# Two-block transformer on one core: product stores moved to ScalarE's queue, an expert tile issued earlier, and unread identity products around the first gather

## The diff under test

The side products are kept in another place, the area of `xs`, in two halves. ScalarE issues each store on its own queue, one block behind its copies, and waits before it writes each half of `xs` until the four stores from that half have landed. Tile 8, whose buffer no longer holds the products, is issued right after tile 3, when the split weights of the side products have been read. TensorE gets 7 products of the identity with itself between the turns of `x` and the turn of the slot numbers, and 5 behind that turn, ahead of the gather. They write to `ps[5]` and nothing reads them.

```diff
+def keep_clock(pe, v, bank, n):
+    for _ in range(n):
+        pe.matmul(bank[:, 0:P], v.ident[:], v.ident[:], start=True, stop=True)
...
-        self.kept = v.nc.alloc_sbuf_tensor_at(v.name("ple_products_kept"), [P, KT, S], F32, offset=v.ring_base)
+        kept = v.nc.alloc_sbuf_tensor_at(v.name("ple_products_kept"), [P, TB, 2, S], F32, offset=v.layer_base + 64 * 1024)
+        self.kept = [kept[:, kt % TB, kt // TB, :] for kt in range(KT)]
...
-    def store(self, sp):
-        for kt in range(KT):
-            sp.wait_ge(*self.copied.ge(kt + 1))
-            sp.dma_start(self.out[:, kt * S:(kt + 1) * S], self.kept[:, kt, :]).then_inc(*self.stored.dma())
+    def store(self, act, kt):
+        act.wait_ge(*self.copied.ge(kt + 1))
+        act.dma_start(self.out[:, kt * S:(kt + 1) * S], self.kept[kt]).then_inc(*self.stored[kt // TB].dma())
...
             loads.issue(sp, loads.APART)
-            products.store(sp)
+            sp.wait_ge(*v.ring.lo_ready(products.p))
+            loads.issue(sp, 8)
             sp.wait_ge(*products.all_summed)
             for g in (9, 10):
                 loads.issue(sp, g)
-            sp.wait_ge(*products.all_stored)
-            loads.issue(sp, 8)
...
             for kt in range(KT):
                 products.keep(act, kt)
+                if kt:
+                    products.store(act, kt - 1)
+            products.store(act, KT - 1)
             act.wait_ge(*norm.rstd.ge(1))
             for n in range(8):
                 h, tb = divmod(n, TB)
                 act.wait_ge(*x_turned.ge(n + 1))
+                if tb == 0:
+                    act.wait_ge(*products.half_stored[h])
...
             for n in range(8):
                 turn(n)
+            pe.wait_ge(*t_copied.ge(1))
+            keep_clock(pe, v, v.ps[5], 7)
             pe.wait_ge(*slots.ge(1))
             for tb in range(TB):
                 last = pe.transpose(v.ps[4][:, tb * NE:(tb + 1) * NE], chosen[:, tb * P:(tb + 1) * P], v.ident[0:NE, 0:NE])
             last.then_inc(*slots_turned.inc())
+            keep_clock(pe, v, v.ps[5], 5)
```

More of the change, by code:

```diff
@@ L2321, in __init__ @@
         self.summed, self.copied = v.sig("ple_product_summed"), v.sig("ple_product_copied")
-        self.stored, self.loaded = v.sig("ple_product_stored"), v.sig("ple_product_loaded")
-        self.all_summed, self.all_copied, self.all_stored = self.summed.ge(KT), self.copied.ge(KT), self.stored.ge(16 * KT)
+        self.stored, self.loaded = [v.sig(f"ple_product_stored{i}") for i in range(2)], v.sig("ple_product_loaded")
+        self.all_summed, self.all_copied, self.half_stored = self.summed.ge(KT), self.copied.ge(KT), [s.ge(16 * TB) for s in self.stored]
         self.all_loaded = self.loaded.ge(16)
@@ L2354, in keep @@
         act.wait_ge(*self.summed.ge(kt + 1))
-        act.activation(self.kept[:, kt, :], self.banks[kt][:], ACT.Copy).then_inc(*self.copied.inc())
-    def store(self, sp):
-        for kt in range(KT):
-            sp.wait_ge(*self.copied.ge(kt + 1))
-            sp.dma_start(self.out[:, kt * S:(kt + 1) * S], self.kept[:, kt, :]).then_inc(*self.stored.dma())
+        act.activation(self.kept[kt], self.banks[kt][:], ACT.Copy).then_inc(*self.copied.inc())
+    def store(self, act, kt):
+        act.wait_ge(*self.copied.ge(kt + 1))
+        act.dma_start(self.out[:, kt * S:(kt + 1) * S], self.kept[kt]).then_inc(*self.stored[kt // TB].dma())
     def load(self, sp, dst):
-        sp.wait_ge(*self.all_stored)
+        for half in self.half_stored:
+            sp.wait_ge(*half)
         sp.dma_start(dst[:], self.out.rearrange("p (k t) -> p k t", k=KT)).then_inc(*self.loaded.dma())
```

## The program it belongs to

```python
def expert_choice_moe(h, w_router, w_gate_e, w_up_e, w_down_e):
    b, s, _ = h.shape
    cap = EC_CAPACITY * s // N_EXPERTS                      # 64 tokens for each of 16 experts
    affinity = jax.nn.softmax((h @ w_router).astype(jnp.float32), axis=-1)
    top_aff, idx = lax.top_k(jnp.swapaxes(affinity, 1, 2), cap)
    bidx = jnp.arange(b)[:, None, None]
    xe = h[bidx, idx]
    hid = jax.nn.silu(jnp.einsum('becd,edf->becf', xe, w_gate_e)) * jnp.einsum('becd,edf->becf', xe, w_up_e)
    ye = jnp.einsum('becf,efd->becd', hid, w_down_e)
    return jnp.zeros_like(h).at[bidx, idx].add(ye * top_aff[..., None].astype(ye.dtype))

for i in range(DEPTH):                                      # DEPTH = 2
    ...                                                     # mixers, merged into x
    x = x + expert_choice_moe(rms_norm(x, g_moe[i]), w_router[i], w_exp_gate[i], w_exp_up[i], w_exp_down[i])
    ple_gate = jax.nn.sigmoid(rms_norm(x, g_ple[i]) @ w_ple_gate[i])
    x = x + ple_gate * (p[i] @ w_ple[i])
```

## The kernel as it stood

| what | value |
|---|---|
| measured time, median of 3 | 3275.19 us |
| profiled execution: its time, and its span | 3273.68 us, 3271.6 us |
| TensorE busy | 3224.2 us, 99% |
| VectorE, ScalarE busy | 1709.6 us (52%), 1154.5 us (35%) |
| share of TensorE in the chain that ended last | 89% |
| expert products (line 2696), 2016 on gathered rows and 1024 on hidden ones | 443.5 us and 224.1 us |
| TensorE's wait for expert tiles before those, both layers | 5.2 us and 4.7 us |
| a store of a side product, from issue to landing, least / median / most | 2.0 / 3.3 / 5.8 us |
| first expert product, layer 1 and layer 2 | at 527.6 us and 1517.2 us |
| the `up` product before which TensorE waited last for its tile, layer 1 and layer 2 | at 936.16 us and 1926.34 us |
| ScalarE has filled all of `xs`, layer 1 | at 519.1 us |

### Its profile

One profiled execution on the slowest core, in us unless ns is written; L12 is line 12 of the kernel. 1 busy time (PEld: TensorE's weight loads), 2 busy tenths in 40 slices (PEclk: granted clock), 3 DMA queues, 4 the chain that ended last, 5 costly groups with the idle time before them and its releaser, 6 DMA issues.

```text
span 3271.6 us, 40558 instructions
## 1 busy us (share of the span) xinstructions
PE 3224.2 (99%) x16642; PEld 2307.8 (71%) x16642; DVE 1709.6 (52%) x2646; ACT 1154.5 (35%) x1803; POOL 78.8 (2%) x78
## 2 busy tenths in 40 slices
PE   8999999999999999999999999999999999999998
PEld 6778886444448778886444438777888888888887
DVE  4775742212137775653222237447666676686665
ACT  5653322000025654323010125455333355452323
POOL 0000000000000000000000000111000010010000
PEclk9999999999999999999999999999999999999999
DMA  6122268999984112268999992321322222223231
GB/s 201 47 65 81 81 249 349 427 426 427 427 353 133 60 57 80 81 251 319 419 427 427 427 396 84 117 78 54 105 99 97 97 91 65 78 90 103 91 103 65
DMA packets 277078, 623.97 MB, mean 191 GB/s; under 512 B 11216, under 2 KB 208624, under 8 KB 228000
## 3 DMA queue, kind: packets, MB, share of 16 engines
q1 hardware_dynamic: 276368, 621.06, 50.1%
q10 hardware_dynamic: 528, 0.32, 0.0%
HBM read 612.93 MB, written 8.42 MB: 190 GB/s over the span
## 4 chain that ended last, share of the span: by engine, by line
PE 89%; DVE 6%; ACT 2%; DMA 2%; issue 1%; POOL 0%; POOLq 0%; DVEq 0%; SPq 0%; ACTq 0%
PE bank L2696 19%; PE bank L546 17%; PE bank L548 16%; PE bank L547 16%; PE bank L2681 4%; DMA expert_w<-in_w_exp_down 2%; PE bank L1729 1%; DVE w_lo L208 1%; PE bank L2736 1%; PE bank L1693 1%; PE bank L2737 1%; PE bank L3114 1%; PE bank L3164 1%; PE bank L3187 1%; ACT w_hi L200 1%
## 5 line engine op out<-in xcount | busy, mean ns | idle before, releaser
L546 PE MATMUL bank<-h_hi,w_hi 128*128 128x512 f32 x1648 | 653.0, 396 | 2.0 <-DVE w_lo L208 1.8
L548 PE MATMUL bank<-h_hi,w_lo 128*128 128x512 f32 x1648 | 642.4, 390 | 0.0
L547 PE MATMUL bank<-h_lo,w_hi 128*128 128x512 f32 x1648 | 641.8, 389 | 0.0
L208 DVE TENSOR_TENSOR w_lo<-w_raw,w_hi 128x2048 fp32r<-128x2048 f32 (+3 forms) x209 | 423.9, 2028 | 141.5 <-ACT w_hi L200 140.7
L2696 PE MATMUL bank<-expert_w,gathered 128*64 128x512 f32 x2016 | 443.5, 594 | 5.2 <-DMA expert_w<-in_w_exp_up 5.2
L200 ACT ACTIVATE w_hi<-w_raw 128x2048 fp32r<-128x2048 f32 (+3 forms) x209 | 355.8, 1702 | 236.8 <-PE bank L548 200.2
L546 PEld LDWEIGHTS bank<-h_hi,w_hi 128*128 128x128 f32 x1648 | 309.5, 188 | 80.1 <-issue 13.4
L548 PEld LDWEIGHTS bank<-h_hi,w_lo 128*128 128x128 f32 x1648 | 309.3, 188 | 65.9
L547 PEld LDWEIGHTS bank<-h_lo,w_hi 128*128 128x128 f32 x1648 | 309.7, 188 | 63.5 <-issue 1.9
L2696 PEld LDWEIGHTS bank<-expert_w,gathered 128*64 128x64 f32 x2016 | 141.4, 137 | 285.2 <-issue 268.2
L2696 PE MATMUL bank<-expert_w,hidden_t 128*64 128x512 f32 x1024 | 224.1, 594 | 4.7 <-DMA expert_w<-in_w_exp_down 4.7
(11 more groups left out here) (488 smaller groups left out, 4773.2 us busy)
## 6 DMA issues: line engine op xcount, KB each, us to landing
expert_w<-in_w_exp_up SPq DMA_DIRECT2D x64, 2048.0 KB, 23.7
expert_w<-in_w_exp_gate SPq DMA_DIRECT2D x62, 2048.0 KB, 24.3
expert_w<-in_w_exp_down SPq DMA_DIRECT2D x62, 2048.0 KB, 25.5
w_raw<-in_ffn_w_up SPq DMA_DIRECT2D x44, 1024.0 KB, 4.9
w_raw<-in_w_branch_gate SPq DMA_DIRECT2D x64, 512.0 KB, 3.7
w_raw<-in_ffn_w_down SPq DMA_DIRECT2D x22, 1024.0 KB, 4.8
w_raw<-in_w_in SPq DMA_DIRECT2D x20, 1024.0 KB, 5.1
w_raw<-in_hgrn_w_in SPq DMA_DIRECT2D x16, 1024.0 KB, 5.1
```

The costliest lines, as they stand in the source:

```text
L208: dve.tensor_tensor(self.w_lo[n % 2][:, 0:e], self.raw[n % self.RAW][:, 0:e], self.w_hi[n % 2][:, 0:e].bitcast(F32), ALU.subtract).then_in ...
L546: pe.matmul(out, st[0], mv[0], start=(j == 0), stop=False)
L547: pe.matmul(out, st[0], mv[1], start=False, stop=False)
L548: last = pe.matmul(out, st[1], mv[0], start=False, stop=(j == len(g.steps) - 1))
```

## Measured

Run time stayed within half a per cent, up by 0.45%.

The changed kernel takes 3289.99 us (median of 5 runs, 3288.87 to 3295.08) against 3275.19 us: 14.8 us more, a ratio of 1.0045 with a 95% interval of 1.0033 to 1.0056. The ratio and its interval are estimated from all runs and can differ a little from the quotient of the two medians. It is slower; 3273.6 us and a range of 3270.0 to 3277.5 us had been predicted. The two profiled executions lie 3290.2 - 3271.6 = 18.6 us apart in span. They are single executions, and that difference can be placed to within 1 us.

What follows compares the result with a forecast made beforehand. Ahead of the expert pairs VectorE's picking, then slot numbers, one-hot matrix and gather on TensorE were taken as the path; behind it, weight loading. Only layer 2's gather gains: 3275.2 - 1.6 = 3273.6 us, range 3270.0 to 3277.5.

Steps and rivals of the forecast that it cites:

- how late a store may land: Second half of xs, layer 1: waits for the last store, 2.0 to 5.8 us behind issue near 515, needed only near 524.
- the way to a slower kernel: Stores beside 2 MB tiles in another queue hold up both gathers by about 3 us: 3279.6 us; slower had chance 0.06.
- The sum: Whole kernel: 3275.2 - 1.6 = 3273.6 us, the gain all from layer 2's gather, layer 1 nothing.
- The mis-sized term: TensorE ahead of the gather: identity products at 0.114 us each fill some 0.8 and 0.6 us of two idle times.
- the gather's clock: Layer 2's gather, partly at clock 0.50, falls from 9.04 to layer 1's 7.41 us, a gain of 1.6 us.
- an earlier tile 8 brings nothing: DMA ahead of the expert pairs: issuing tile 8 sooner only moves the gap forward and brings almost nothing.

## Afterwards

### Why the prediction was wrong

**The main cause.** The changed kernel is 14.8 us slower (ratio 1.0045, 1.0033 to 1.0056) because the eight stores of side products now share the DMA engines with the 2 MB expert tiles 8, 9 and 10, which SyncE issues before the stores have landed (at 497.65, 513.21 and 513.6 us in layer 1, where the stores are issued from 505.0 to 513.9 us), while ScalarE must not overwrite the kept products with `xs` until they have landed. The median store of layer 1 took 8.4 us in place of 2.4 us, and the last one 16.1 us in place of 3.0 us. So the gather of the first pair ended late, and the first expert product came 9.3 us (layer 1) and 9.9 us (layer 2) later, counted from the turn of the affinities. With only tiles 9, 10 and 8 held back until the stores had landed, and all else as in the change, the kernel took 3276.46 us against 3276.64 us for the kernel before, a ratio of 1.0001 (0.9991 to 1.0010).

**The step that failed: how late a store may land.** The prediction gave the second half of `xs` a wait for the last store "2.0 to 5.8 us behind its issue near 515 us" and called that harmless, as the half is needed near 524 us. The 2.0 to 5.8 us had been measured in SyncE's queue, where tiles 9 and 10 were issued only behind the stores and tile 8 last of all. The change took that order away. The last store of layer 1 was issued at 513.9 us and landed at 530.0 us. The duration was carried over from a schedule that the change itself undid. As the way to a slower kernel the prediction did name this mechanism, stores beside 2 MB tiles in another queue that hold up the second half of `xs`, but with about 3 us for each layer, where 9.3 and 9.9 us were lost, with 1.6 us still gained, and with a chance of 0.06 for any slower outcome.

**What was left out: the wait of the first half.** The sum had no term for it. The last of the four stores of the first half lands at about 517.7 us in layer 1, ScalarE starts on `xs` 3.3 us later than before (517.70 against 514.38 us), and the last three turns of `x` on TensorE wait for banks that those rescales free. TensorE idled 3.08 us and went on at a granted clock of 0.50 (1.2 GHz) from 518 to 524 us, so that the turns, and then the 7 identity products, took longer and stood ahead of the slot numbers. With tiles 9 and 10 held back and tile 8 issued early, which leaves only this first wait, the kernel took 3279.77 us against 3275.98 us (ratio 1.0009, 0.9999 to 1.0018, so not clear of noise), with ScalarE waiting 5.49 us and 1.97 us for stores in the two layers of its trace.

**The mis-sized term: the identity products.** The prediction put them at the 0.114 us of one turn each, 0.8 and 0.6 us for 7 and 5. Each shows as two entries in the trace; the 7 took 1.73 us at full clock, 0.25 us each, and 3.19 us at half clock in layer 1 of the changed kernel; the 5 took 1.38 us. The estimate was short by a factor of two. The Trainium skill, "TensorE: Matmul & The Clock Gate", section "Terms", says that the transpose mode of trn2 is four times faster for FP32; by the traces here a product of the identity costs 0.25 us against 0.114 us for a turn of the same shape, a factor of 2.2, and here the measurement decides. Added to the kernel before by themselves they still fitted into TensorE's waits, with 0.41 and 0.18 us left ahead of the turn of the slot numbers. They are not the cause of the loss: without them the changed kernel took 3295.0 us, ratio 1.0058 (1.0040 to 1.0076), which overlaps the change's own interval.

**What held: the gather's clock.** Added to the kernel before by themselves, the identity products brought the gather of layer 2 from 9.04 to 7.38 us, and the two stretches from the turn of the affinities to the first expert product together from 51.3 to 49.7 us, 1.6 us as forecast. The time was 3275.35 us against 3276.64 us (0.9994, 0.9985 to 1.0004): too small to be told by the medians. In the changed kernel this gain is lost under the waits. In layer 2 TensorE idled 5.06 us between the halves of the gather, and the second half ran at a granted clock of 0.50 from 1529 to 1534 us and took 6.38 us, where 3.84 us were measured at full clock in layer 1.

**What held: an earlier tile 8 brings nothing.** Before the change tile 8 of layer 1 landed at 533.3 us, and its kind (`down`) was first used at 564.1 us, so nothing waited for it. In the changed kernel the DMA share is 0.00 from 530 to 535 us: everything that may be fetched ahead had landed, and the next tile waited for TensorE. The first gate tile behind that point was issued 7.13 us after the first expert product both before and after. So what delays the first expert product delays the end by about as much, 19.2 us of the stretches against 18.6 us of the spans in the two profiled executions. Next to nothing of the loss is caught up in the expert stage, although DMA ran there at a share of 1.01 before the change (1600 to 1700 us).

**Not the queue by itself.** The kernel before with its stores moved to ScalarE's queue took 3275.93 us (0.9999, 0.9989 to 1.0008), though the two stores issued beside tiles 9 and 10 took 6.2 and 8.8 us in layer 1: late stores cost only where something waits for them. And with the stores in SyncE's queue, between tile 8 and tiles 9 and 10, the changed kernel took 3281.22 us (1.0014, 1.0004 to 1.0024): the wait of the first half stays (3.48 us in layer 1), that of the second half shrinks from 9.96 to 1.30 us. The Trainium skill, "DMA: Bandwidth & Descriptors", section "Issuing engines are not separate DMA queues", says that transfers issued by different engines run on the same 16 DMA engines and interleave. The trace agrees: with the share of those engines at 1.00 or above from 500 to 525 us, no store of the changed kernel's layer 1 landed sooner than 6.5 us after its issue.

**How the last store came to 16.1 us** is seen in part. From 517 to 523 us in layer 1 of the changed kernel the two queues moved about as many packets, but those of the tiles (first row) were four times as large as those of the stores (second row), so the stores had a fifth of the 2.52 MB. The columns are packets, MB, and the packets' share of the time of the 16 DMA engines:

```profile
q1 hardware_dynamic: 258, 2.02, 79.6%
q10 hardware_dynamic: 263, 0.50, 21.7%
```

That fifth went to the last three stores in turn. From 524 to 530.1 us, just past the landing, the stores' queue moved only 20 packets more, 0.03 MB, while the tiles' moved 1.62 MB:

```profile
q1 hardware_dynamic: 215, 1.62, 62.8%
q10 hardware_dynamic: 20, 0.03, 1.4%
```

So a small share of the bytes accounts for the lateness up to about 524 us and not for the last 6 us. Why the last packets took so long, so that the store outlasted tile 9 (landed at 524.7 us) and landed just ahead of tile 10 (530.6 us), stays open. The Trainium skill, "DMA: Bandwidth & Descriptors", section "Queues, rings and completion order", says that a transfer's semaphore increment lands only after every earlier write of that DMA engine, across its queues; no run here shows whether that is what held the last 6 us.

### What to carry to other kernels

The landing time of a transfer belongs to what else is under way when it is issued. When a change lets bulk loads start sooner or moves a small store to another queue, price the store beside those loads, and list every instruction that waits for it, the first of its buffers as well as the last. Before issuing a prefetch earlier, ask whether its consumer ever waits: here tile 8 had landed some 30 us before its first use even in the kernel before, so the earlier tile could gain nothing and could only hold back the stores.

### What the runs showed of the hardware

- A 256 KB store took 2.0 us from issue to landing with no tile under way, 6.5 to 10.2 us with 2 MB tiles under way in another queue (the first seven of layer 1 in the changed kernel), and 7.1 to 10.6 us behind tile 8 in the same queue; the longest were 16.1 and 17.2 us, each for the last store, issued just behind two tiles in the other queue.
- With both queues at work they moved about as many packets (263 and 258 in 6 us), and the queue with the larger packets four fifths of the bytes.
- Whether the clock falls at the first gather is not fixed for a layer. In layer 1 the gather took 7.41 us in one execution of the kernel before, and 9.04 us with only the stores' queue changed, where TensorE had idled less ahead of the slot numbers (0.75 against 1.34 us) but also 0.73 us between its turns. With the identity products and no wait inside the gather it took 7.37 or 7.38 us in both layers of all four such kernels.
- ScalarE's own issue of a store mostly shows as 0.33 us in its queue, and the copies kept their spacing of 1.36 us; with the stores in ScalarE's queue alone the time was 3275.93 us against 3276.64 us.
